# Seven half products in a feed-forward: the order of rounding, weights and PSUM banks at its start

### What does this kernel compute?

```python
def rmsnorm(x, g):
    xf = x.astype(jnp.float32)
    xf = xf * lax.rsqrt(jnp.mean(xf * xf, axis=-1, keepdims=True) + EPS)
    return (xf * g.astype(jnp.float32)).astype(x.dtype)
def swiglu_ffn(x, g, w_in, w_out):
    h = rmsnorm(x, g) @ w_in
    gate, up = jnp.split(h, 2, axis=-1)
    return (jax.nn.silu(gate) * up) @ w_out
...
    x = x + 0.5 * swiglu_ffn(x, lw['norm_ffn1'], lw['w_ffn1_in'], lw['w_ffn1_out'])
...
    x = x + 0.5 * swiglu_ffn(x, lw['norm_ffn2'], lw['w_ffn2_in'], lw['w_ffn2_out'])
```

### What was edited?

In the loop over the steps ScalarE rounds step `j` before it squares step `j`; the squares come in two halves with a semaphore count each, and those of the last two steps go to other buffers. The order of the weight operands becomes A11, A12, S1, S3, S2, S4, A22; in units 0 and 1 TensorE takes the products in three orders (first pair of unit 0, first pair of unit 1, last pair), and unit 1 starts each product when its own bank has been read, as unit 2 does. Unit 1's sums go to another buffer than the one that is stored. One weight load of 1 MB becomes two of 512 KB, blocks 0 and 2 first. From unit 2 on S2 is rounded and split in the even unit that uses it, not in the odd one before, and M1 waits for the first of two final multiplications.

```diff
-A11, A12, S2, S1, S3, S4, A22 = range(7)
+A11, A12, S1, S3, S2, S4, A22 = range(7)
...
+AS_WEIGHTS_COME = ("M1", "M2", "M5", "M7", "M6", "M3", "M4")
+AS_BANKS_COME = ("M6", "M7", "M5", "M2", "M4", "M3", "M1")
+UPPER_BANKS_FIRST = ("M5", "M6", "M7", "M1", "M2", "M4", "M3")
...
+        def squares_of(j):
+
+            if j == PREPS - 1:
+                return [b12[:], sums[:, 1]]
+            return [sums[:, 1], by_halves(inv[:])[:, :, 1, :]] if j == PREPS - 2 else [sq[:, 0:2], sq[:, 2:4]]
...
-                def load_up(f):
-                    if f:
+                def load_up(f, half):
+
+                    if f and half == 0:
+                        sp.wait_ge(w_ready, N * (f - 1) + S3 + 1)
+                        sp.wait_ge(s_made, (N - 2) * f)
+                    elif f:
                         sp.wait_ge(w_ready, N * f)
-                    sp.dma_start(raw[:].rearrange("p b c -> p (b c)"), w_in[f]).then_inc(up_landed, 16)
+                    sp.dma_start(raw[:, half::2, :], w_in[f].rearrange("p (b c) -> p b c", b=4)[:, half::2, :]
+                                 ).then_inc((up_landed, up_rest_landed)[half], 16)
...
+                load_up(1, 0)
+                load_up(1, 1)
+                store(0)
                 for u in range(2, U - 1):
-                    store(u - 2 if u == 2 else u - 1)
-                    if u == 2:
-                        store(1)
-                    if u % 2 == 0 and u // 2 + 1 < FT:
-                        load_up(u // 2 + 1)
+                    more = u % 2 == 0 and u // 2 + 1 < FT
+                    if more:
+                        load_up(u // 2 + 1, 0)
+                    store(u - 1)
+                    if more:
+                        load_up(u // 2 + 1, 1)
...
-                    if j:
+                    if j == PREPS - 1:
+                        act.wait_ge(turned, 4 * PREPS)
+                    elif j and j < PREPS - 2:
                         act.wait_ge(sq_summed, j)
-                    act.activation(sq.rearrange("p (i h) c -> p i h c", h=HALVES), x_block(xT, j), ACT.Square
-                                   ).then_inc(sq_ready, 1)
+                    for n, out in enumerate(squares_of(j)):
+                        if n and j == PREPS - 1:
+                            act.wait_ge(sq_summed, j)
+                        act.activation(out, x_block(xT, j)[:, n], ACT.Square).then_inc(sq_ready, 1)
...
-                for a in (S2, S1, S3, S4, A22):
+                for a in (S1, S3, S2, S4, A22):
                     round_w(0, a)
                 for j in range(1, PREPS):
+                    round_h(j)
+                    if j == K_PAIRS:
+                        first_copy(0)
+                        if not summed_before:
+                            root(0)
                     if not summed_before:
                         square(j)
-                        if j == PREPS - 1:
-                            root(1)
-                    round_h(j)
-                    if j == K_PAIRS:
-                        if not summed_before:
-                            root(0)
-                        first_copy(0)
+                if not summed_before:
+                    root(1)
+                first_copy(1)
+                for a in (A11, A12):
+                    round_w(1, a)
                 gate(0)
-                first_copy(1)
-                for a in (A11, A12, S2, S1, S3):
+                for a in (S1, S3):
                     round_w(1, a)
...
-                    if u >= 4:
-                        act.wait_ge(prod_ready, 2 * (u - 1))
+                    act.wait_ge(prod_ready, 2 * (u - 1))
                     act.activation(gate_view(u)[:, 0, :], p_bank[:, 0:COLS], ACT.Copy).then_inc(m1_copied, 1)
                     if more:
                         round_w(f + 1, A11)
                         round_w(f + 1, A12)
                     if u % 2 == 0:
+                        round_w(f, S2)
                         round_w(f, S4)
...
                     act.activation(v[:], p_bank[:, 0:COLS], ACT.Copy).then_inc(v_copied, 1)
-                    if more:
-                        round_w(f + 1, S2)
...
+                        last = kp == K_PAIRS - 1
+                        if not summed_before and u and last:
                             square_sums(PREPS - 1)
-                            pe.wait_ge(rms_ready, 2 * HALVES)
                         pe.wait_ge(h_ready, u * K_PAIRS + kp + 1)
-                        for n, m in enumerate(PRODUCTS):
+                        turns = AS_WEIGHTS_COME
+                        if u and kp == 0:
+                            turns = AS_BANKS_COME
+                        elif last:
+                            turns = UPPER_BANKS_FIRST
+                        for m in turns:
                             if u == 0 and kp == 0:
                                 pe.wait_ge(w_ready, PRODUCTS[m][0] + 1)
-                            mm = steps(bank(n)[:, 0:COLS], u, m, [kp], kp == 0, kp == K_PAIRS - 1, True)
-                            if kp == K_PAIRS - 1:
+                            if u and kp == 0:
+                                if m == "M1":
+                                    pe.wait_ge(first_m1, 1)
+                                else:
+                                    pe.wait_ge(first_steps, added[m])
+                                if m == "M2" and not summed_before:
+                                    pe.wait_ge(rms_ready, HALVES)
+                            if last and m == "M1" and not summed_before:
+                                if u:
+                                    pe.wait_ge(rms_ready, 2 * HALVES)
+                                else:
+                                    square_sums(K_PAIRS - 1)
+                            mm = steps(bank(number[m])[:, 0:COLS], u, m, [kp], kp == 0, last, True)
+                            if last:
                                 mm.then_inc(m_ready, 1)
...
-                        if u < 4:
-                            pe.wait_ge(first_steps, 2 * N)
-                        else:
-                            pe.wait_ge(prod_ready, 2 * (u - 1))
+                        if u == 2:
+                            pe.wait_ge(first_m1, 2)
+                        elif u > 3:
+                            pe.wait_ge(prod_ready, 2 * (u - 1) - 1)
...
-                def first_unit(u):
+                def first_unit(u, between):
...
-                    if u:
-                        dve.wait_ge(act_stored, 16)
...
+                    dve.tensor_tensor(c22, c21, m5, ALU.add).then_inc(first_steps, 1)
+                    between()
+                    if u == 0 and not summed_before:
+                        dve.wait_ge(rms_ready, HALVES)
+                    dve.wait_ge(m_ready, made_at[u, "M2"])
+                    dve.tensor_tensor(s[:, 0, :], s[:, 0, :], m2, ALU.add).then_inc(first_steps, 1)
+                    dve.wait_ge(m_ready, made_at[u, "M4"])
                     dve.wait_ge(first_steps, step + 4)
...
                 scale_gate(0)
+                rest_w(1, A11)
+                first_unit(1, lambda: rest_w(1, A12))
                 scale_twice(0)
                 multiply(0)
-                first_unit(1)
-                for a in (A11, A12, S2, S1, S3):
+                for a in (S1, S3):
                     rest_w(1, a)
-                invert(1)
-                scale_gate(1)
                 for u in range(2, U):
...
+                    if u % 2 == 0:
+                        rest_w(f, S2)
...
-                        rest_w(f + 1, S2)
```

More of the change, by code:

```diff
@@ L351, in ffn_stage @@
     bank = lambda n: bank_a[:, n, :] if n < 4 else bank_b[:, n - 4, :]
-    order = [(u, m) for u in range(2) for m in PRODUCTS]
+    order = [(u, m) for u in range(2) for m in UPPER_BANKS_FIRST]
     for u in range(2, U):
@@ L385, in ffn_stage @@
         h_raw, squares_at = tensor_at("h_raw", operand, at["h_lo"]), tensor_at("h_squares", operand, at["h_hi"])
-        sq = squares_at[:, 1, 0:4, K_PAIRS - 1, :]
         raw = tensor_at("w_raw", [P, 4, K_PAIRS * P], at["raw"])
@@ L394, in ffn_stage @@
         inv = tensor_at("inv", [P, HALVES * HALF], at["inv"])
+        sq = squares_at[:, 1, 0:4, K_PAIRS - 1, :]
+        def squares_of(j):
+            if j == PREPS - 1:
+                return [b12[:], sums[:, 1]]
+            return [sums[:, 1], by_halves(inv[:])[:, :, 1, :]] if j == PREPS - 2 else [sq[:, 0:2], sq[:, 2:4]]
         def act_slot(g, op):
@@ L440, in ffn_stage @@
         h_hi_ready, h_ready, pads_ready = map(core.sem, ("h_hi_ready", "h_ready", "pads_ready"))
-        up_landed, s_made, w_hi_ready, w_ready = map(core.sem, ("up_landed", "s_made", "w_hi_ready", "w_ready"))
+        up_landed, up_rest_landed, s_made, w_hi_ready, w_ready = map(
+            core.sem, ("up_landed", "up_rest_landed", "s_made", "w_hi_ready", "w_ready"))
         m_ready, first_steps, first_m1 = map(core.sem, ("m_ready", "first_steps", "first_m1_copied"))
```

(134 more changed lines are left out.)

### What did one profiled run look like?

The page is one execution under the profiler, slowest core; times in us unless marked ns, Lnnn a source line. Parts: engine busy times, 40 slices in busy tenths (PEclk is TensorE's granted clock), DMA queues, the critical chain, the costliest instruction groups (busy, mean ns, idle before and its releaser), DMA issues. The chain is left out here.

```text
span 3405.5 us, 49715 instructions
## 1 busy us (share of the span) xinstructions
PE 2919.5 (86%) x20104; PEld 2774.3 (81%) x20104; DVE 1555.5 (46%) x2766; ACT 972.5 (29%) x2021; POOL 426.4 (13%) x328
## 2 busy tenths in 40 slices
PE   4699999999899958996799995696475999998998
PEld 3699999999799947996799993496455999998997
DVE  3455565543351122342445552524436566565443
ACT  2233333311242222120434441412323333333211
POOL 3233333000000000000000000000015333230000
PEclk8799999999999976897569997798677999999999
DMA  2022212411234321211400004101200212214211
GB/s 81 31 69 73 74 64 73 166 64 64 80 52 50 126 100 58 66 38 41 121 7 13 1 1 127 52 25 38 72 26 32 73 65 73 77 61 157 90 64 53
DMA packets 103607, 221.36 MB, mean 65 GB/s; under 512 B 13684, under 2 KB 75156, under 8 KB 96276
## 3 DMA queue, kind: packets, MB, share of 16 engines
q1 hardware_dynamic: 98404, 207.88, 19.5%
q10 hardware_dynamic: 4976, 10.31, 0.8%
HBM read 172.85 MB, written 49.36 MB: 65 GB/s over the span
## 5 line engine op out<-in xcount | busy, mean ns | idle before, releaser
L712 PE MATMUL ffn_gate_up<-ffn_h_hi,ffn_w 128*128 128x272 f32 x1912 | 573.5, 300 | 183.2 <-DVE ffn_h_lo L832 66.5
L714 PE MATMUL ffn_gate_up<-ffn_h_hi,ffn_w 128*128 128x272 f32 x1912 | 563.8, 295 | 0.0
L713 PE MATMUL ffn_gate_up<-ffn_h_lo,ffn_w 128*128 128x272 f32 x1912 | 562.4, 294 | 0.0
L712 PEld LDWEIGHTS ffn_gate_up<-ffn_h_hi,ffn_w 128*128 128x128 f32 x1912 | 370.8, 194 | 203.7 <-issue 92.3
L713 PEld LDWEIGHTS ffn_gate_up<-ffn_h_lo,ffn_w 128*128 128x128 f32 x1912 | 371.7, 194 | 0.0
L714 PEld LDWEIGHTS ffn_gate_up<-ffn_h_hi,ffn_w 128*128 128x128 f32 x1912 | 371.1, 194 | 0.0
L837 DVE TENSOR_TENSOR ffn_w<-ffn_w_raw,ffn_w 128x512 fp32r<-128x512 f32 x264 | 224.1, 852 | 170.5 <-ACT ffn_w L603 165.9
L984 DVE SCALAR_TENSOR_TENSOR x<-ffn_down,x 128x364 f32<-128x364 f32 (+1 forms) x240 | 126.5, 535 | 328.5 <-PE ffn_down L309 328.5
L603 ACT ACTIVATE ffn_w<-ffn_w_raw 128x512 fp32r<-128x512 f32 x264 | 155.4, 623 | 152.3 <-DMA ffn_w_raw<-in_w_ffn_in 80.6
L1390 PE MATMUL ssd_hid_ps<-ssd_pages,ssd_cmp_w 128*128 128x128 f32 (+1 forms) x1280 | 171.3, 298 | 0.0
L307 PE MATMUL mix_ps<-h_mix_hi,mix_w_hi 128*128 128x364 f32 x480 | 161.6, 337 | 9.0 <-issue 6.0
(11 more groups left out here) (473 smaller groups left out, 6865.3 us busy)
## 6 DMA issues: line engine op xcount, KB each, us to landing
ffn_w_raw<-in_w_ffn_in SPq DMA_DIRECT2D x44, 1024.0 KB, 5.6
scratch_ffn_act<-ffn_prod SPq DMA_DIRECT2D x88, 272.0 KB, 2.7
ffn_h_raw<-scratch_ffn_act SPq DMA_DIRECT2D x44, 544.0 KB, 6.8
mix_w_raw<-in_w_mix SPq DMA_DIRECT2D x20, 512.0 KB, 3.6
ffn_h_raw<-in_w_ffn_out SPq DMA_DIRECT2D x16, 512.0 KB, 9.3
ssd_pages<-in_cmp_pages SPq DMA_DIRECT2D x64, 128.0 KB, 2.1
sn_slc_pages<-in_slc_pages SPq DMA_DIRECT2D x64, 128.0 KB, 2.1
ffn_w_sum<-in_w_ffn_out SPq DMA_DIRECT2D x14, 512.0 KB, 11.1
```

The source lines that it names most:

```text
L712: pe.matmul(out, hi, x_hi, start=start, stop=False, skip_group_check=chained)
L713: pe.matmul(out, hi, x_lo, start=False, stop=False, skip_group_check=chained)
L714: mm = pe.matmul(out, lo, x_hi, start=False, stop=stop, skip_group_check=chained)
```

### How fast was the old version?

| what | value |
|---|---|
| median of 3 runs | 3403.52 us (3393.12 to 3404.36) |
| profiled execution, its span | 3407.41 us, 3405.5 us |
| TensorE busy over the span | 2919.5 us (86%) |
| TensorE busy, granted clock, 0 to 190 us (start of the first feed-forward) | 108.46 us, 0.84 |
| the same, 190 to 700 us (its units and the begin of its down projection) | 477.07 us, 0.99 |
| the same, 2530 to 2700 us (start of the second feed-forward) | 116.41 us, 0.85 |
| waits of TensorE, 2530 to 2700 us: weights' rests (`ffn_w` L837), activations' rests (`ffn_h_lo` L832), `first_unit` (`ffn_sums` L859) | 21.2, 20.8, 3.7 us |
| one step's 16 square sums on TensorE, at 30 and at 43 us | 3.07, 2.02 us |
| squares, round and rest of one step `j` | 1.11, 1.77, 2.14 us |
| GpSimd's four sums of one step | 0.76 us each |

### What was expected?

TensorE was taken as bound by a ring at the first feed-forward's start and by waits elsewhere; 44 (first start) + 10 (second start) + 20 (steady units) = 74 us gained, hence 3330 us, 3297 to 3362 in 8 of 10 cases.

### Faster or slower?

The kernel now needs 4.0% less time.

The changed kernel took 3263.62 us (3256.64 to 3269.97, 4 runs) against 3403.03 us: ratio 0.9596, 95% interval 0.9565 to 0.9627.

A forecast was written before the change was run, and what follows sets the result against it.

The forecast's parts named there:

- half loads and the earlier release: Steady units: half-size weight loads and M1's earlier release take 10 us of TensorE's waits per feed-forward, 20 us in both.
- these 26 us: Steady units of a feed-forward: TensorE waits 18.1 us for `v` and 8.0 us for the second multiplication.
- The ring at the start: First feed-forward's start: rounding ahead of squares shrinks steps from 11.74 us to TensorE's own 6.6; 29 us gained.
- The rest of the first start: First feed-forward's start beyond the 29 us: 5, 4 and 6 us more, 44 us there in all.
- the first wait for weights: First feed-forward's start: the 9.4 us wait for S2 shrinks as S1 and S3 come first; 5 us gained.
- the hand-over between units: First feed-forward's start: starting each bank as it is read takes 4 of the 8.1 us between units.
- unit 2's earlier rounding: First feed-forward's start: early rounding for unit 2, without the wait for a store, takes 6 us.
- The second feed-forward's start: Waits 21.2 us for weights, 20.8 for activations; no squares, GpSimd's chain stays; 10 us gained.
- The feared cost: Even units: S2's rest before VectorE's first sum, second half load behind a store; 168 us lost, 3498 us; slower 0.02.

### Why the forecast had the direction and half of the size

- **Main cause: the weight load started early enough, and both stops of each weight tile went with it.** Half of the next 1 MB of weights is requested before the present tile is used up. With that alone put into the old kernel it took 3323.55 us against 3402.81 us, 79 of the 139 us gained; with both halves requested at the old moment 3380.42 us, only 20 gained. In the old kernel ScalarE waited for weights in nearly every odd unit (19 waits, 38.0 us in a feed-forward; with the change 3, 3.8 us), which held up VectorE's sum, the gate, the copy of `v` that TensorE waits for, and then the multiplications that free M1's bank.
- **The step that failed: in the steady units, after the first two, the forecast lets "half loads and the earlier release" take "10 of these 26 us in each feed-forward", and gives no reason for the share.** These units gained 39.1 and 41.4 us, 60 of the 65 us by which the forecast fell short, for three reasons. The waits for `v` and for the second multiplication were treated as two costs that would shrink in part; they were one chain from one late load, and both went to nearly nothing (30.7 us to 0.5 us; 1.1 us in 350 us with the early half loads alone). The 26 us were read from a window that leaves out two of the 20 weight tiles; over all of them it is 30.7. And a wait was taken as the whole price of a stop: each of the 40 stops cost TensorE 0.22 us more in busy time (429.3 to 420.5 us for nearly as many matmuls). 30.7 + 8.8 is the 39 us.
- **The earlier release of M1 was credited and was worth nothing** where weights come early: with M1 waiting for both multiplications again, the kernel took 3258.20 us, no slower. With the load in one piece instead the kernel took 3308.66 us: the other edits kept some 35 us of the 80 that the steady units gained, so the parts overlap and their prices can't be added. Whether the release or the later S2 does this then was not tried.
- **The ring at the start (TensorE waits for the rest, the rest for the round, the round for the squares, the squares for TensorE's last sums) was right: 29 us forecast, 30 measured.** With the squares ahead of the rounding again the kernel took 3294.03 us and the steps went from about 6 to 11 or 12 us. Its make-up was off, so that the sum agrees is in part luck: the forecast gave nearly all to waits, while in the traces 21.9 of 31 us are idle time and 9.1 us busy time, most of it matmuls at the lower clock level (55.44 us busy at a granted clock of 0.83, 46.35 us at 0.97). In each of the four waits of 5.2 us with the squares first the granted clock fell to 0.50, and the matmuls behind it began there. The Trainium skill (TensorE: Matmul & The Clock Gate, "HAM oscillation — how this bites in real kernels") says that a wait repeated in every tile can throttle the engine anew each time; the trace agrees.
- **The rest of the first start was forecast at 15 us (5 for the first wait for weights, 4 for the hand-over between units, 6 for unit 2's earlier rounding) and came to about 22**: 53.9 us gained up to the third tile's load, less the 31.6 us by which that load came later with the squares ahead of the rounding. By TensorE's waits, those for weights fell from 21.0 to 11.2 us and the hand-over between units from 8.1 to 1.3 us; no run parts them. One reading behind the 15 was wrong: the first wait for weights, 9.4 us, was not for S2. The old kernel takes M3 third, and M3 needs S4, whose rest comes fourth of the five sums and blocks; TensorE went on at 26.39 us, 3 us after S2's rest. With the products taken as their weights come these waits are 5.2 us in all, but the step's last products are followed by the sums of squares at 27.87 us in place of 29.95: 2 us gained, where 5 were counted.
- **The second feed-forward's start was right in its sum: 10 us forecast, 8.2 measured.** GpSimd's chain stayed, as said: ScalarE's rounding still waits 26.5 us for GpSimd's sums (26.3 before), and TensorE 23.5 us for the activations' rests (20.8). Its waits for weights fell from 21.2 to 9.4 us; no run parts this start.
- **The feared cost did not come.** The forecast's way to slower was S2's rest ahead of VectorE's first sum in even units and the second half load behind a store, 4 us in each even unit; TensorE's waits in 421 us of steady units are 0.5 us in all.

### What carries over to other kernels?

A wait inside a helper engine, here ScalarE's 38.0 us for loads in one feed-forward's steady units, can be the one root of several short waits of the main engine: follow each of them back before giving a share to each edit, and price a removed root with all its stops and their restarts. Where a buffer is used up in parts, request its first part as soon as that part is free: here 57 to 59 of the 79 us hung on the earlier request, and beside it M1's finer wait was worth nothing.

### What did the runs show of the hardware?

A stop of TensorE costs more than the wait shown. At one stop in the old kernel the two starts that follow it come 1.04 and 0.20 us after the ones before them, where 0.125 us is usual: 0.99 us lost with a wait of 0.76 us. Over 40 stops the difference is about 0.22 us each (429.28 us busy with them, 420.48 without, both at a granted clock of 1.00).

GpSimd's sums stretch beside VectorE's subtractions that make the activations' rests. Timeline of the changed kernel, GpSimd and then VectorE:

```profile
39.90 0.77 POOL L580 TENSOR_TENSOR ffn_h_raw<-ffn_h_raw,ffn_b 128x272 f32<-128x272 f32 x1
40.62 2.67 POOL L582 TENSOR_TENSOR ffn_h_raw<-ffn_h_raw 128x272 f32<-128x272 f32 x1
```

```profile
40.12 2.55 DVE L886 TENSOR_TENSOR ffn_h_lo<-ffn_h_raw,ffn_h_hi 128x1904 fp32r<-128x1904 f32 x1 [1.03 <-ACT ffn_h_hi L644]
```

A sum of 0.77 us takes 2.67 us and ends 0.6 us behind the rest, which itself takes 2.55 instead of the old kernel's 2.14 us. The Trainium skill (SBUF — State Buffer, "SBUF: two separate sides") says that the two engines share a port pair that one holds for a whole instruction; the trace agrees in kind. In the changed kernel's first start ScalarE's rounding waits 0.2 to 2.3 us for GpSimd's sums in six of the eight steps, and TensorE has four waits of 0.3 to 2.1 us for rests left; that the one makes the other was not tried by a run.
